# A LayerNorm begun inside the projection ahead of it, and one third's modulation given to ScalarE and GpSimd

**Profile.** How to read it: one execution, slowest core, us unless ns; L and a number is a source line. 1 busy time by engine, 2 the same in 40 slices (tenths; PEclk the granted TensorE clock), 3 DMA queues, 4 the chain that set the end, 5 groups by cost and what they waited for, 6 DMA issues and landing times. The chain is left out here.

```text
span 3016.1 us, 45960 instructions
## 1 busy us (share of the span) xinstructions
PE 2822.7 (94%) x17561; PEld 2537.7 (84%) x17561; DVE 1511.3 (50%) x2672; ACT 900.6 (30%) x1814; POOL 425.3 (14%) x682
## 2 busy tenths in 40 slices
PE   7899999987999999999979999997889999999996
PEld 3557667777999999999978688777879999999995
DVE  1023566545644443443572888654465435445355
ACT  1113443221521120211132678763052112012122
POOL 0000000001111111111100144661101111111110
PEclk8999979979999999999989999998989999999997
DMA  8440000011011111111112156002111111111111
GB/s 341 137 160 1 22 8 1 1 49 35 30 46 44 49 44 47 49 36 56 35 58 75 36 175 198 1 8 100 33 33 46 42 49 46 46 49 38 54 38 65
DMA packets 53506, 179.54 MB, mean 60 GB/s; under 512 B 7272, under 2 KB 16040, under 8 KB 48328
## 3 DMA queue, kind: packets, MB, share of 16 engines
q1 hardware_dynamic: 51008, 173.85, 17.4%
q10 hardware_dynamic: 2344, 3.61, 0.6%
HBM read 163.31 MB, written 13.51 MB: 59 GB/s over the span
## 5 line engine op out<-in xcount | busy, mean ns | idle before, releaser
L751 PE MATMUL ps<-t_hh,t_wh 128*128 128x352 f32 x2112 | 687.5, 326 | 9.2 <-DVE t_hl L507 9.2
L751 PE MATMUL ps<-t_hl,t_wh 128*128 128x352 f32 x2112 | 680.7, 322 | 0.0
L751 PE MATMUL ps<-t_hh,t_wlo 128*128 128x352 f32 x2112 | 680.3, 322 | 0.0
L867 DVE TENSOR_TENSOR t_wlo<-t_wraw,t_wh 128x1024 fp32r<-128x1024 f32 (+2 forms) x152 | 164.7, 1085 | 738.1 <-POOL t_wh L728 738.1
L751 PEld LDWEIGHTS ps<-t_hh,t_wh 128*128 128x128 f32 x2112 | 399.2, 189 | 11.9 <-DVE t_hl L507 10.8
L751 PEld LDWEIGHTS ps<-t_hl,t_wh 128*128 128x128 f32 x2112 | 400.0, 189 | 0.7 <-issue 0.5
L751 PEld LDWEIGHTS ps<-t_hh,t_wlo 128*128 128x128 f32 x2112 | 398.9, 189 | 0.0
L842 ACT ACTIVATE t_u<-ps 128x320 f32<-128x320 f32 (+1 forms) x352 | 122.9, 389 | 914.4 <-PE ps L751 856.5
L751 PE MATMUL ps<-t_sh,t_wh 128*128 128x352 f32 x1056 | 341.3, 323 | 2.2 <-DVE t_xT L942 1.7
L751 PE MATMUL ps<-t_sl,t_wh 128*128 128x352 f32 x1056 | 340.8, 323 | 0.0
L751 PE MATMUL ps<-t_sh,t_wlo 128*128 128x352 f32 x1056 | 340.8, 323 | 0.0
(11 more groups left out here) (351 smaller groups left out, 4602.6 us busy)
## 6 DMA issues: line engine op xcount, KB each, us to landing
t_wraw<-in_wfi SPq DMA_DIRECT2D x88, 512.0 KB, 3.6
t_wada<-in_wada SPq DMA_DIRECT2D x32, 1024.0 KB, 6.5
t_bdsa<-in_wada SPq DMA_DIRECT2D x32, 512.0 KB, 5.5
t_wraw<-in_wfo SPq DMA_DIRECT2D x32, 384.0 KB, 3.1
t_wraw<-in_wfo SPq DMA_DIRECT2D x32, 320.0 KB, 2.9
t_bdsa<-in_wo SPq DMA_DIRECT2D x15, 512.0 KB, 8.0
t_xT<-in_xT SPq DMA_DIRECT2D x1, 4224.0 KB, 20.3
x_scratch<-t_xT SPq DMA_DIRECT2D x1, 4224.0 KB, 13.3
```

The lines of the kernel that those rows point to most:

```text
L751: mm = nc.tensor.matmul(ps[:, bank, 0:NT], w[:, b, k], x[:, slots[k], cols], start=k == n == 0, stop=k == total - 1 and n == 2)
L867: nc.vector.tensor_tensor(wlo[:, b, 0:k], raw[:, b, 0:k], wh[:, b, 0:k].bitcast(F32), ALU.subtract) \
```

**Timings so far.**

| what | value |
|---|---|
| three timed runs | 3017.64 us median (3015.44 to 3021.36) |
| the profiled execution: own time, span | 3017.93 us, 3016.1 us |
| mean granted TensorE clock | 0.951 |
| TensorE (PE) busy | 2822.7 us, 94% of the span |
| VectorE (DVE) busy | 1511.3 us, 50% |
| ScalarE (ACT) busy | 900.6 us, 30% |
| GpSimd (POOL) busy | 425.3 us, 14% |

**Reference program.**

```python
def layer_norm(x, g, b):
    xf = x.astype(F32)
    mu = jnp.mean(xf, -1, keepdims=True)
    var = jnp.mean(jnp.square(xf - mu), -1, keepdims=True)
    return ((xf - mu) * lax.rsqrt(var + LN_EPS) * g + b).astype(x.dtype)

for l in range(2):
    h = x * (1 + sc_m) + sh_m
    out = mix_even(h) if l == 0 else mix_odd(h)           # ends in a projection (w_out)
    x = layer_norm(DN_ALPHA * x + g_m * out, ...)
    h = x * (1 + sc_f) + sh_f
    out = conv_ffn(h)                                     # w_in, convolution, silu gate, w_out
    x = layer_norm(DN_ALPHA * x + g_f * out, ...)
```

**Modification.** The last round of a projection is reordered by thirds: both feature tiles of the first third, then of the second, then of the third. A third's mean is taken as soon as its two tiles are added, and its centring, squaring, sum, root and inverse are put between the remaining products. Multiplying the first third is also done ahead of the block's end. The `Norm` object therefore exists before the projection, and its semaphores are kept over the recycling between blocks; squares of the first two thirds go to the room that later holds the high part (`self.room`). In the next block the first third is modulated as before, the weights' low parts (`between`) come behind it, and the second third is modulated by ScalarE into `hT` and rounded by GpSimd, where VectorE and ScalarE did these before. The third third's 32 sample tokens are modulated by VectorE for four tiles at once, and ScalarE copies them rounded. `square`, `root`, `centre`, `invert` and `normed` are the former inner functions, now methods with the same instructions. The result at the end uses the same scheme. Cut to its core:

```diff
-    def recycle(self):
-
-        self.nc.clear_and_free_semaphores(self.held)
+    def recycle(self, *norms):
+
+        kept = [s for norm in norms for s in norm.S.values()]
+        gone = [s for s in self.held if not any(s is k for k in kept)]
+        self.nc.clear_and_free_semaphores(gone)
         self.nc.all_engine_barrier()
-        self.held = []
+        self.held = kept
...
+            norm.gpsimd(pool)
...
+            norm.early_scalar(act)
...
+            def last(u, t):
+                if t == 0:
+                    pe.wait_ge(S["w_lo"], LAST * 2 + (u + 1))
+                unit(LAST, u, t, False)
             tiles(0, True)
-            with pe.Fori(1, ROUNDS) as i:
+            with pe.Fori(1, LAST) as i:
                 tiles(i, False)
-            means(m, pe, tally, S["tallied"], S["mean"])
+            norm.early_tensor(pe, last, tally, S["tallied"], S["mean"])
...
+            def drain(i, u, t, at):
+                bank = u * NTOK + t
+                dve.wait_ge(S["ready"], i * BANKS + (at + 1))
+                for s, c0, cn in segments(t):
+                    x = m.xT[:, bass.ds(i * 2 + u, 1), t * NT + c0:t * NT + c0 + cn].rearrange("p a n -> p (a n)")
+                    g = m.mods[:, bass.ds(i * 2 + (gate + u), 1), s:s + 1].rearrange("p a n -> p (a n)")
+                    ins = nc.vector.scalar_tensor_tensor(x, ps[:, bank, c0:c0 + cn], g, x, ALU.mult, ALU.add)
+                ins.then_inc(S["added"], 1)
...
+            def last(u, t):
+                at = 2 * t + u
+                drain(LAST, u, t, at)
+                tallied(LAST, u, t, at, at + NTOK - 1 if u else t)
...
+            with dve.Fori(0, LAST) as i:
+                tiles(i)
+            norm.early_vector(dve, last, S["mean"])
+
+
+def mean(m, pe, tally, t, tallied, done):
...
+    def squares(self, t):
+
+        return self.room if t < 2 else self.hT
...
+    def early_tensor(self, pe, product, tally, tallied, done):
+        m = self.m
+        product(0, 0)
+        product(1, 0)
+        product(0, 1)
+        mean(m, pe, tally, 0, tallied, done)
+        product(1, 1)
+        product(0, 2)
+        mean(m, pe, tally, 1, tallied, done)
+        self.total(pe, 0)
+        product(1, 2)
+        self.hand_out(pe, 0)
+        mean(m, pe, tally, 2, tallied, done)
+        self.total(pe, 1)
+
+    def early_scalar(self, act):
+        nc = self.m.nc
+        act.wait_ge(self.S["folded"], self.folds)
+        nc.scalar.activation(self.m.fold[:, 0, 0:1], self.m.eps[:], ACT.Sqrt)
+        self.square(act, 0, 0)
+        self.square(act, 0, 1)
+        self.root(act, 0)
+        self.square(act, 1, 0)
+        self.square(act, 1, 1)
+
+    def early_vector(self, dve, drained, done):
+        drained(0, 0)
+        drained(1, 0)
+        drained(0, 1)
+        self.centre(dve, 0, done)
+        drained(1, 1)
+        drained(0, 2)
+        self.centre(dve, 1, done)
+        self.invert(dve, 0)
+        drained(1, 2)
+        self.normed(dve, 0)
+        dve.wait_ge(done, NTOK)
+        dve.wait_ge(self.S["summed"], 2)
...
+    def rounded(self, pool):
+        nc, S, at = self.m.nc, self.S, self.cols[1]
+        for half, ks in enumerate(self.HALVES):
+            pool.wait_ge(S["h"], 2 + half + 1)
+            nc.gpsimd.tensor_copy(self.split[0][:, ks, at], self.hT[:, ks, at]).then_inc(S["hi"], 1)
...
         def modulated(t, half, to, done):
             act.wait_ge(S["normed"], 2 * t + half + 1)
             ks = self.HALVES[half]
+            last = t == NTOK - 1
+            at = slice(t * NT, TP if last else (t + 1) * NT)
             for k in range(ks.start, ks.stop):
-                for s, c0, cn in segments(t):
-                    at = slice(t * NT + c0, t * NT + c0 + cn)
-                    ins = nc.scalar.activation(to[:, k, at], m.xT[:, k, at], ACT.Identity,
-                                               bias=self.shift[:, k, s:s + 1], scale=self.scale[:, k, s:s + 1])
+                ins = nc.scalar.activation(to[:, k, at], m.xT[:, k, at], ACT.Identity,
+                                           bias=self.shift[:, k, 0:1], scale=self.scale[:, k, 0:1])
+            if last:
+                act.wait_ge(S["h"], 2 * t + half + 1)
+                ins = nc.scalar.activation(to[:, ks, TP:N], self.hT[:, ks, TP:N], ACT.Copy)
             ins.then_inc(S[done], 1)
...
-        act.wait_ge(S["folded"], 1)
-        nc.scalar.activation(self.rs[:, N - 1:N], m.eps[:], ACT.Sqrt)
-        square(0, 0)
-        square(0, 1)
-        square(1, 0)
-        root(0)
-        square(1, 1)
         act.wait_ge(S["folded"], self.folds)
+        self.root(act, 1)
         if self.final:
             result(0)
-            root(1)
-            square(2, 0)
-            square(2, 1)
-            root(2)
+            self.square(act, 2, 0)
+            self.square(act, 2, 1)
             result(1)
+            self.root(act, 2)
             result(2)
             return
         modulated(0, 0, self.split[0], "hi")
         modulated(0, 1, self.split[0], "hi")
-        root(1)
-        modulated(1, 0, self.split[0], "hi")
-        modulated(1, 1, self.split[0], "hi")
-        square(2, 0)
-        square(2, 1)
-        root(2)
+        self.square(act, 2, 0)
+        self.square(act, 2, 1)
+        modulated(1, 0, self.hT, "h")
+        modulated(1, 1, self.hT, "h")
+        self.root(act, 2)
         modulated(2, 0, self.split[0], "hi")
         modulated(2, 1, self.split[0], "hi")
...
         def modulate(t, half):
 
             dve.wait_ge(S["normed"], 2 * t + half + 1)
             ks = self.HALVES[half]
+            last = t == NTOK - 1
+            at = slice(t * NT, TP if last else (t + 1) * NT)
+            if last:
+                by_tile = [P, HALF, TS]
+                own = [x[:, ks, 1:2].broadcast_to(by_tile) for x in (self.scale, self.shift)]
+                h = self.hT[:, ks, TP:N]
+                nc.vector.tensor_tensor(h, m.xT[:, ks, TP:N], own[0], ALU.mult).then_inc(S["own"], 1)
             for k in range(ks.start, ks.stop):
-                for s, c0, cn in segments(t):
-                    at = slice(t * NT + c0, t * NT + c0 + cn)
-                    ins = nc.vector.tensor_scalar(self.hT[:, k, at], m.xT[:, k, at], self.scale[:, k, s:s + 1],
-                                                  self.shift[:, k, s:s + 1], ALU.mult, ALU.add)
+                ins = nc.vector.tensor_scalar(self.hT[:, k, at], m.xT[:, k, at], self.scale[:, k, 0:1],
+                                              self.shift[:, k, 0:1], ALU.mult, ALU.add)
+            if last:
+                dve.wait_ge(S["own"], half + 1)
+                ins = nc.vector.tensor_tensor(h, h, own[1], ALU.add)
             ins.then_inc(S["h"], 1)
...
-        centre(0)
-        centre(1)
-        if between:
-            between()
         dve.wait_ge(S["folded"], self.folds)
-        inverse(0)
-        normed(0)
         if self.final:
+            self.invert(dve, 1)
             result(0)
-            centre(2)
+            self.centre(dve, 2)
             for t in (1, 2):
-                inverse(t)
-                normed(t)
-                result(t)
+                self.normed(dve, t)
+                if t == 1:
+                    result(t)
+                    self.invert(dve, 2)
+            result(2)
             return
         modulate(0, 0)
+        self.invert(dve, 1)
+        low(0, 0)
         modulate(0, 1)
-        low(0, 0)
         low(0, 1)
-        inverse(1)
-        normed(1)
-        centre(2)
-        for half in range(2):
-            modulate(1, half)
-            low(1, half)
-        inverse(2)
-        normed(2)
+        between(0)
+        between(1)
+        self.centre(dve, 2)
+        self.normed(dve, 1)
+        low(1, 0)
+        self.invert(dve, 2)
+        low(1, 1)
+        self.normed(dve, 2)
         for half in range(2):
             modulate(2, half)
             low(2, half)
...
+                        if unit == 2 and half == 1:
+                            norm.hand_out(pe, 2)
                         pe.wait_ge(norm.S["low"], KT // HALF * t + half + 1)
                         ks = range(HALF * half, HALF * half + HALF)
                         mm = product(bank, b, hh, hl, slice(t * NT, (t + 1) * NT), range(KT), ks, KT)
                     mm.then_inc(S["u_ready"], 1)
                     if unit == 1:
                         norm.total(pe, 2)
-                    if unit == 2:
-                        norm.hand_out(pe, 2)
-
-            norm.tensor(pe)
...
+            result.early_tensor(pe, last, tally, S["tallied"], S["mean"])
...
+            result.early_scalar(act)
 
         @block.vector
         def _(dve):
@@ -868,12 +962,7 @@
                     .then_inc(S["w_lo"], 1)
 
             items = list(plan.walk())
-            def first_tiles():
-
-                for b in range(2):
-                    split_lo("up", 1, b, b)
-
-            norm.vector(dve, first_tiles)
```

(160 more changed lines are left out.)

97 lines of the change are left out of this document (35 added, 62 removed).

**Effect.** Faster: a run takes 1.1% less time than it did.

The changed kernel took 2985.54 us, the median of four runs (2983.47 to 2990.57), beside 3018.85 us for the kernel before (median of four, 3015.44 to 3021.36): a ratio of 0.9893, 95% interval 0.9876 to 0.991. It is faster by 33.3 us.

What follows compares the result with a forecast made beforehand. TensorE, busy 94% of the span, was taken to lose time at four seams behind VectorE's norm chain; gains of 10 to 12 us twice, 7 and 4 sum to 31 to 35, taken as 31: 2987 us, 8 in 10 between 2976 and 3000.

Steps and rivals of the forecast that it cites:

- the seams that were named: Four handovers from a projection to a LayerNorm: two into an FFN, one into the odd mixer, the last; 31 to 35 us.
- The first product of the next projection 8 us earlier: At the first seam, about 19 us left after the last product against 27, so the next projection starts 8 us earlier.
- Its nine terms: After the last product: drain 1.3, multiply 3.1, block change about 2, modulate 1.6, inverse 1.2, 1.6, 1.6, 1.6, weights' low part 1.2.
- the first product would now wait for the weights' low part: At the start of the next projection, its first product waits for the weights' low part, 1.2 us, last in the list.
- The sixth product about 12 us earlier: Behind the first seam, following the same durations through second and third thirds, the sixth product ends about 12 us earlier.
- 10 to 12 us for each FFN seam: At each of the two seams into an FFN, a gain of 10 to 12 us.
- 7 us at the seam into the odd mixer: At the seam into the odd mixer, a gain of 7 us, since other work already fills TensorE there.
- 4 us at the end: Last seam, 30 us serial chain: early part saves about 10, later block start and queued root give back 6.
- The third third's modulation: In the next block after a seam, the change shortens the third third's modulation; no size given.
- The reordered last round: Danger at each seam: TensorE waits for VectorE's centring and its clock cools, 3 us or more; with a stalled entry, near 3025.
- The second third given to ScalarE and GpSimd: Modulation moves from VectorE to ScalarE, rounding to GpSimd: no large work added, one chain lengthened, which could stall the entry.

Runs made afterwards that it cites:

- the first pair: First traces of the changed kernel and the kernel before, no further edit; their kernels' medians were 2985.54 and 3018.85 us.
- second traces: Changed kernel and kernel before each executed once more with no edit, for a second trace; 2985.18 and 3019.57 us, one run each.

**Why the prediction was right.**

The forecast was 2987 us with a range of 2976 to 3000; 2985.54 was measured, and the seams that were named carried it. The main cause of the 33.3 us is that two centrings, one inverse and one multiply of the norm now run beside the projection's last products instead of behind them, so that VectorE's serial chain at each seam is shorter: at the first seam it is 15.9 us from the last addition to the next projection's first product, where it was 26.4. One step was tested by itself: with the multiply of one third alone put back behind the block change, 3.15 us of VectorE, three of the four seams grew by 2.2 to 2.6 us and the kernel took 2990.96 us. That the other steps count in the same way is read from the order of instructions. A smaller part, about 3 of the 33 us by an estimate from the traces, is TensorE's clock, which the prediction did not count. So the mechanism was right, and two sizes in it came out right partly by luck.

- The first product of the next projection 8 us earlier at an FFN seam: it came 7.75 us earlier, at 40.1 instead of 47.9 us counted from the last low part of the projection's weights. The prediction listed what is left behind the last product and called it about 19 us against 27. Its nine terms add up to 15.2, not 19; 15.9 was measured, every term near its size but one modulation of 3.0 us instead of 1.6. The other way, it put nothing for the last addition coming later; TensorE's means and first sum of squares between the products put it 2.8 us back (24.2 instead of 21.4 us behind the weights' last low part). The two errors nearly cancel, and in that the 8 was luck. The step that the first product would now wait for the weights' low part was right: TensorE's last wait there is for it, 5.7 us.
- The sixth product about 12 us earlier, 10 to 12 us for each FFN seam: 11.4 and 10.5 us by two traces each. VectorE's chain, which the forecast followed, gave 9.2 to 9.6 of them, up to the end of the third third's last low part. The rest came from TensorE's clock: from there to the sixth product the kernel before took 8.1 us at a granted clock of 0.73 to 0.74 at three of the four FFN seams in its two traces, and 6.1 us at 1.00 at the fourth; the changed kernel took 6.1 to 6.2 us at 1.00 at all four. Averaged over the two traces, 2.0 us at three of four seams is 1.5 a seam, 3 us for both. The prediction had the clock only as a danger. Whether the change keeps the clock up there or chance did is not shown: with nothing but the second third's modulation given to ScalarE and GpSimd in the kernel before, it stayed up at both FFN seams too.
- 7 us at the seam into the odd mixer: 5.2 by two traces each, and 2.1 in the first pair alone, 8.3 in the second. The first product did come 7.0 us earlier (34.6 instead of 41.5 us behind the last low part). What took 5 of them back in the first pair was not the change: TensorE worked without a pause from there on, and its granted clock happened to be 0.77 in the changed kernel's trace and 0.87 in that of before (51.1 and 45.6 us for the same products); second traces gave 0.82 and 0.81, and 48.1 and 48.4 us.
- 4 us at the end: 6.0. The sum said that the early part saves about 10 us of the last block's chain, and that the block's later start and a root queued behind a result give back 6. VectorE began the block 6.4 us later, counted from the last low part of the weights (22.8 instead of 16.4 us behind it), but its chain there shrank from 30.4 to 17.9 us, by 12.4, with the 2.0 us wait for that root already in it. The saving was the term that was too small.
- The third third's modulation was said to be shortened. It is not: from its first instruction to the end of its last low part VectorE took 7.9 us before and after. The forecast's sum put no gain on it.
- The reordered last round might have stalled TensorE and cooled it: it did not. From the start of the weights' last low part to 732.0 us at the first seam TensorE was busy for 24.8 of 25.4 us, at a granted clock of 1.00.
- The second third given to ScalarE and GpSimd was counted as a shift of little weight. It had none: with that part undone the kernel took 2986.58 us, and with nothing but that part put into the kernel before 3019.52 us beside 3019.73.
- Left out was a collision. The second half's modulation by VectorE took 3.01 us instead of 1.58 because GpSimd was rounding weights at that time; these 1.4 us lie ahead of the first product, and they fit in what the 19 us held beyond its terms.

**What to carry to other kernels.**

Where a chain of short steps on one engine keeps the busiest engine waiting between two stages, order the last products of the stage so that a part of its output is final early, and run that part's steps beside the products that are left; here a step of 3.15 us was worth 2.2 to 2.6 us at three of four seams. Count what the early steps cost the engine that they run beside, here 2.8 us, and which wait becomes the last one, here that for the next weights' low part. Relieving VectorE of the second third, whose modulation stood behind the first product, moved nothing here. And where a stage mixes dense and sparse work of TensorE, take a second trace before a few microseconds there are put down to a change.

**What the runs showed of the hardware.**

The granted clock of TensorE can fall behind bursts of 8-column products, even while the engine never pauses. In the changed kernel's first trace, behind the bursts of 32 and 48 such products (start and end of a stretch, its length, busy us of PE, PEld, DVE, ACT and POOL, each with its instructions, then granted clock, DMA share and GB/s):

```profile
1551.50:1557.10 5.60, 5.60 (x18) 5.10 (x19) 0.41 (x1) 0.00 (x0) 0.00 (x0) 0.51 0.00 0
1557.10:1562.40 5.30, 5.30 (x36) 5.30 (x35) 4.85 (x9) 2.99 (x6) 0.00 (x0) 1.00 0.48 204
1562.40:1568.00 5.60, 5.60 (x49) 5.60 (x49) 4.80 (x8) 3.53 (x9) 0.00 (x0) 0.93 0.91 388
1568.00:1574.20 6.20, 6.20 (x22) 6.20 (x23) 0.00 (x0) 0.00 (x0) 0.00 (x0) 0.51 0.75 261
```

The stretches of 0.51 are TensorE at 1.2 GHz, with 18 and 22 products in them; that of 1.00 has 36 in less time. It does not fall every time: behind the burst of 32 in the first trace of the kernel before, the next 8.4 us had a granted clock of 1.00. The Trainium skill's page "TensorE: Matmul & The Clock Gate", section "What's actually happening", gives the same two levels, of which the lower is the default and activity releases the higher one. The trace agrees, with the addition that a granted 0.5 was seen under an engine that the profile calls busy. When it falls differs between executions: 45.6 and 48.4 us for the same products at the seam into the odd mixer, in two executions of the kernel before.

VectorE's work and GpSimd's rounding hold each other up. GpSimd in the changed kernel, first seam:

```profile
740.49 2.42 POOL L501 CAST t_wh<-t_wraw 128x1024 fp32r<-128x1024 f32 x2 [32.07 <-DMA t_wraw<-in_wfi]
754.88 1.37 POOL L507 CAST t_hh<-t_h_ffn 128x1408 fp32r<-128x1408 f32 x1 [11.96 <-ACT t_h_ffn L532]
757.17 2.03 POOL L507 CAST t_hh<-t_h_ffn 128x1408 fp32r<-128x1408 f32 x1 [0.93 <-ACT t_h_ffn L532]
```

The four modulations at 740.84 ran beside the casts at 740.49 and took 3.01 us instead of 1.58. In the run with one multiply put back behind the block change, it was the first four, beside the casts, that took 3.20 us, and the second four, alone, took 1.58. The rounding at 757.17 took 2.03 us; VectorE's low part (756.35 to 757.97) was under way when it began. The one at 754.88, with VectorE idle, took 1.37. The Trainium skill's page "SBUF — State Buffer", section "SBUF: two separate sides", says that the two engines share a pair of ports under an exclusive lock held for a whole instruction. The trace agrees in size: the longest modulation took 1.18 us, where the usual one takes 0.44.
